# Products that nobody reads, placed in TensorE's waits around norms, in the routing and in two mixers

### What is the reference?

```python
def rms_norm(z, g):
    return z * lax.rsqrt(jnp.mean(z * z, axis=-1, keepdims=True) + EPS) * g

def even_layer(x, ...):                      # layer 0
    p = rms_norm(x, norm_pre_mix) @ w_in     # 1024 -> 2816
    ya = rwkv7_mix(p[..., :A_IN], *rwkv_p)   # 8 heads of 64
    yb = gmlp_mix(p[..., A_IN:], *gmlp_p)    # chunks of 128
    y = jnp.concatenate([ya, yb], axis=-1) @ w_out
    x = x + rms_norm(y, norm_post_mix)
    return x + rms_norm(swiglu(rms_norm(x, norm_pre_ffn), *ffn_p), norm_post_ffn)   # width 2816

def odd_layer(x, ...):                       # layer 1
    p = rms_norm(x, norm_pre_mix) @ w_in     # 1024 -> 2056
    yc = s5_mix(p[..., :C_WIDTH], *s5_p)     # 32 groups, 64 complex states
    yd = mamba2_mix(p[..., C_WIDTH:], *m2_p) # 8 heads of 64, chunks of 128
    y = jnp.concatenate([yc, yd], axis=-1) @ w_out
    x = x + rms_norm(y, norm_post_mix)
    # 8 experts of width 3584, the best 2 of each token
    return x + rms_norm(moe_swiglu(rms_norm(x, norm_pre_ffn), *moe_p), norm_post_ffn)
```

### What does the change do?

A new helper, `keep_busy`, multiplies the identity by the first columns of the constants, 512 or 256 of them in float32, into a PSUM bank whose content nobody reads before it is written anew. It is called ahead of the transposes of each norm (4, 10, 11 and 10 products) and behind them in norms 0 and 1 (6 and 4), once in the first mixer (7), three times in the second (24, 14 and 22 products of 256 columns), and three times in the routing (3, 2 and 3). All calls stand ahead of a wait of TensorE. Nothing is removed or moved, and no other engine's program changes.

```diff
--- before.py
+++ after.py
@@ -412,8 +412,14 @@
                     dve.tensor_tensor(dst[:, 1, ks, ts], xn[:, ks, ts], dst[:, 0, ks, ts].bitcast(F32),
                                       ALU.subtract).then_inc(xp_lo, 1)
-        def pe_norm(pe, k):
-
+        def keep_busy(pe, bank, products, cols=NB):
+
+            for _ in range(products):
+                pe.matmul(ps[:, bank, NB - cols:], ident, consts[:, 0:cols], start=True, stop=True)
+
+        def pe_norm(pe, k, before=0, after=0):
+
+            keep_busy(pe, 3, before)
             for c in range(NC):
                 pe.wait_ge(scaled, 2 * k + c + 1)
                 for q in range(2):
@@ -421,6 +427,7 @@
                         f = (4 * q + j) * P
                         last = pe.transpose(ps[:, 2 * c + q, j * P:(j + 1) * P], xs[:, c, f:f + P], ident)
                     last.then_inc(norm_t, 1)
+            keep_busy(pe, 7, after)
         def pe_out(pe, first, mixer, products=range(16)):
@@ -507,7 +514,7 @@
         def pe_mix0(pe):
             pe.wait_ge(s_init, 32)
-            pe_norm(pe, 0)
+            pe_norm(pe, 0, before=4, after=6)
             pe.wait_ge(xp_lo, 4)
             for n in range(IN_STEPS):
@@ -555,6 +562,7 @@
                     last = pe.transpose(ps[:, c, i * P:(i + 1) * P], pm[:, 8 + i, c * P:(c + 1) * P], ident)
                 last.then_inc(rows_done, 1)
+            keep_busy(pe, 7, 7)
             pe.wait_ge(wide_ready, 1)
             spread(pe, flat(knorm), 6).then_inc(spread_done, 1)
@@ -1045,7 +1053,7 @@
                 body(n, 0)
         def pe_ffn(pe):
-            pe_norm(pe, 1)
+            pe_norm(pe, 1, before=10, after=4)
             pe.wait_ge(xp_lo, 8)
             def step(n, r):
@@ -1255,7 +1263,7 @@
                 sp.dma_start(slot_tiles(s), w[:, :, s * NB:(s + 1) * NB]).then_inc(loaded[s], 16)
         def pe_mix1(pe):
-            pe_norm(pe, 2)
+            pe_norm(pe, 2, before=11)
             pe.wait_ge(xn_ready, 12)
             def in_job(job):
@@ -1316,6 +1324,7 @@
                                      w_small[:, 0, j, :], start=j == 0, stop=j == KT - 1)
             last.then_inc(dt_done, 1)
             bu(2)
+            keep_busy(pe, 4, 24, T)
             pe.wait_ge(p1_ready, 8)
             pe.wait_ge(xc_ready, 2)
@@ -1352,6 +1361,7 @@
             last.then_inc(jobs, 1)
             s5_y(1)
             bu(3)
+            keep_busy(pe, 5, 14, T)
             pe.wait_ge(seg_ready, 3)
             pe.wait_ge(ssd_dve, 3)
@@ -1369,6 +1379,7 @@
                                  xdec[:, g * T:(g + 1) * T], start=True, stop=True)
             last.then_inc(jobs, 1)
             s5_y(2)
+            keep_busy(pe, 5, 22, T)
             pe.wait_ge(mats1, 4)
             pe.wait_ge(ssd_act, 9)
@@ -1753,7 +1764,7 @@
                 sp.dma_start(out[c * P:(c + 1) * P, :], x_rows[:, c, :]).then_inc(out_done, 16)
         def pe_moe(pe):
-            pe_norm(pe, 3)
+            pe_norm(pe, 3, before=10)
             for c in range(NC):
                 pe.wait_ge(xn_ready, 14 + 2 * c)
                 for j in range(KT):
@@ -1761,12 +1772,14 @@
                                      w_small[:, 1, j, :], start=j == 0, stop=j == KT - 1)
             last.then_inc(logits_done, 1)
+            keep_busy(pe, 7, 3)
             pe.wait_ge(sel_ready, 1)
             for n, terms in enumerate(((("lt", 0),), (("one", 0), ("lt", 1)), (("one", 0), ("one", 1)))):
                 for i, (name, c) in enumerate(terms):
                     last = pe.matmul(ps[:, 5, n * NE:(n + 1) * NE], const(name), sel[:, c, :],
                                      start=i == 0, stop=i == len(terms) - 1)
             last.then_inc(ranks_done, 1)
+            keep_busy(pe, 7, 2)
             def gather(q, bank):
```

### Where does the old version spend its time?

One profiled execution on the slowest core, in us unless ns is written; L12 is line 12 of the kernel. 1 busy time (PEld: TensorE's weight loads), 2 busy tenths in 40 slices (PEclk: granted clock), 3 DMA queues, 4 the chain that ended last, 5 costly groups with the idle time before them and its releaser, 6 DMA issues.

```text
span 1723.1 us, 22014 instructions
## 1 busy us (share of the span) xinstructions
PE 1597.1 (93%) x8306; PEld 1335.9 (78%) x8306; DVE 1296.4 (75%) x1077; ACT 944.5 (55%) x730; POOL 174.6 (10%) x125
## 2 busy tenths in 40 slices
PE   6988997999797576999999999999999999999996
PEld 6968957999776444788788788788788888887885
DVE  4695436954346945788888888898888888898887
ACT  4431124343311212576777777777777777777775
POOL 0026208900012311000000000000000000000000
PEclk9978998999988787899999999999999999999998
DMA  9200016565602115599999999999999999999993
GB/s 349 99 13 1 1 49 238 166 203 186 195 13 80 43 54 203 172 377 338 341 376 338 342 368 337 349 365 343 339 373 336 345 374 326 355 374 324 358 367 121
DMA packets 189343, 427.74 MB, mean 248 GB/s; under 512 B 6897, under 2 KB 49009, under 8 KB 174962
## 3 DMA queue, kind: packets, MB, share of 16 engines
q1 hardware_dynamic: 188434, 424.44, 68.9%
q0 software_dynamic: 576, 2.10, 0.4%
q10 hardware_dynamic: 288, 0.59, 0.1%
HBM read 426.05 MB, written 1.05 MB: 248 GB/s over the span
## 4 chain that ended last, share of the span: by engine, by line
PE 85%; DVE 8%; issue 3%; ACT 2%; POOL 1%; DMA 0%; DVEq 0%; ACTq 0%; SPq 0%; POOLq 0%
PE ps L1813 36%; PE ps L1805 16%; PE ps L1075 7%; PE ps L1269 3%; PE ps L432 3%; PE ps L1063 3%; PE ps L522 3%; PE ps L1776 2%; PE ps L1783 2%; PE ps L1790 2%; PE ps L612 1%; PE ps L628 1%; PE ps L626 1%; ACT split L1689 1%; DVE split L1036 1%
## 5 line engine op out<-in xcount | busy, mean ns | idle before, releaser
L1695 DVE TENSOR_TENSOR split<-ring,split 128x2048 fp32r<-128x2048 f32 x339 | 775.9, 2291 | 142.3 <-ACT split L1689 141.5
L1689 ACT ACTIVATE split<-ring 128x2048 fp32r<-128x2048 f32 x339 | 649.7, 1919 | 268.5 <-PE ps L1813 169.5
L1813 PE MATMUL ps<-split,xg_parts 128*128 128x512 f32 x2688 | 645.3, 396 | 4.5 <-DVE xg_parts L1969 4.5
L1813 PEld LDWEIGHTS ps<-split,xg_parts 128*128 128x128 f32 x2688 | 502.6, 189 | 117.3 <-issue 15.3
L1805 PE MATMUL ps<-split,ht_parts 128*128 128x512 f32 x1344 | 316.5, 391 | 0.0
L1805 PEld LDWEIGHTS ps<-split,ht_parts 128*128 128x128 f32 x1344 | 250.6, 188 | 51.2
L1036 DVE TENSOR_TENSOR split<-ring,split 128x2048 fp32r<-128x2048 f32 x33 | 95.7, 2903 | 64.5 <-ACT split L1031 64.5
L1075 PE MATMUL ps<-xn_parts,split 128*128 128x256 f32 x1056 | 131.4, 287 | 4.5 <-DVE xn_parts L412 3.9
L1075 PEld LDWEIGHTS ps<-xn_parts,split 128*128 128x128 f32 x1056 | 130.5, 195 | 5.9 <-DVE xn_parts L412 4.1
L1031 ACT ACTIVATE split<-ring 128x2048 fp32r<-128x2048 f32 x33 | 63.2, 1915 | 117.8 <-PE ps L1075 79.8
L1063 PE MATMUL ps<-split,act_parts 128*128 128x512 f32 x264 | 61.8, 390 | 0.3 <-DVE split L1036 0.3
(11 more groups left out here) (362 smaller groups left out, 1478.7 us busy)
## 6 DMA issues: line engine op xcount, KB each, us to landing
ring<-l_moe_w_gate_dram SPq DMA_DIRECT2D x114, 1024.0 KB, 5.2
ring<-l_moe_w_up_dram SPq DMA_DIRECT2D x113, 1024.0 KB, 5.5
ring<-l_moe_w_down_dram SPq DMA_DIRECT2D x112, 1024.0 KB, 5.3
ring<-l_w_in_dram SPq DMA_DIRECT2D x19, 1024.0 KB, 8.3
ring<-l_ffn_w_gate_dram SPq DMA_DIRECT2D x11, 1024.0 KB, 5.2
ring<-l_ffn_w_up_dram SPq DMA_DIRECT2D x11, 1024.0 KB, 5.2
ring<-l_ffn_w_down_dram SPq DMA_DIRECT2D x11, 1024.0 KB, 4.9
ring<-l_w_out_dram SPq DMA_DIRECT2D x4, 2048.0 KB, 12.0
```

Of the source, the lines that this page charges most:

```text
L1689: act.activation(split[:, n % 3, 0, :], raw, ACT.Copy).then_inc(hi_ready, 1)
L1695: dve.tensor_tensor(split[:, n % 3, 1, :], raw, split[:, n % 3, 0, :].bitcast(F32), ALU.subtract).then_inc(lo_ready, 1)
L1813: last = pe.matmul(ps[:, 2 + 2 * (u % 2) + (kind == "up"), :], xg_parts[:, a, 4 * half + j, :], w[:, b, j, :], start=half == j == a == b == 0,
```

### How long did it take before?

| stretch | TensorE, from the trace | idle before it, us |
|---|---|---|
| norm 0 | transposes from 9.89, in-products from 19.02 us | 9.89 and 5.48 |
| first mixer, factors spread over heads | 97.25 us | 6.82 |
| norm 1 | transposes from 266.53, first products from 273.85 us | 9.26 and 3.88 |
| norm 2 | transposes from 475.61, in-products from 480.07 us | 10.55 and 0.78 |
| second mixer | transposes from 563.45 us | 12.15 |
| second mixer | products of line 1361 from 580.43 us | 1.81 |
| second mixer | products of line 1380 from 609.03 us | 11.39 |
| norm 3 | transposes from 670.47, router from 673.93 us | 10.03 and 0 |
| routing | ranks from 683.35, gather from 687.15, first expert products from 696.90 us | 2.58, 1.50 and 3.21 |

### What happened to the run time?

New time over old: 0.9898, so faster.

The kernel with the change takes 1707.56 us (median of 4 runs, 1706.97 to 1710.53), beside 1726.05 us for the kernel before in the same session: 18.5 us less by the medians. The measured ratio, which isn't quite the quotient of the medians, is 0.9898, 95% interval 0.9884 to 0.9912. The profiled execution has a span of 1705.9 us against 1723.1 us.

The account below looks back on a forecast made before the run. The prediction took TensorE, resuming at half clock after long waits, to bound the kernel nearly everywhere. Its terms came to 22.7 us together, less 2 us for overruns, giving a forecast of 1705 us, between 1698 and 1713.

Parts of the forecast that it names:

- A restart at half clock costs 2.4 us, and norms 1 and 2 give 3.4 us each.: Behind norms 1 and 2: the restart, about 2.4 us, and about 1 us of transposes, so 3.4 us each.
- The dummies fit their waits and take 0.87 us each.: In norm 2: 512-column dummies take about 0.87 us at full clock; 11 take 9.6 us and fit the 10.55 us wait.
- Norm 3 and the routing give 8 us of 11, as the clock may fall behind the router.: Transposes, router, gather, ranks and first expert products sum to 11 us; 8 taken, as the router may lose the clock again.
- Norm 0 gives 2.4 us and the first mixer 2.5.: Norm 0 gives its restart, 2.4 us; the first mixer about 2.5 us, as VectorE is busy beside TensorE.
- The second mixer gives 3 us.: Second mixer, mostly VectorE's: short TensorE pieces at half clock give about 4 us at most; 3 us taken.
- The experts follow at the same pace.: Behind the routing, the experts follow at the same pace, so the gain made ahead of them stays.
- The dummies don't hold the clock, and the kernel takes 1760 us: Dummies at 1.2 GHz take 1.75 us each, each norm loses some 8 us, kernel about 1760 us; chance of slower 0.03.

### Why was the prediction right, and which sizes were off?

The forecast was 1705 us (1698 to 1713); the kernel takes 1707.56 us where the one before takes 1726.05.

**The main cause is that TensorE, on the path almost everywhere, does its real work behind the waits at 2.4 instead of 1.2 GHz.** The mean granted clock went from 0.953 to 0.985, and the real instructions behind the waits came down to 0.53 to 0.57 of their length, near the ratio of the clocks: 16 transposes from 3.68 to 1.97 us, the router from 6.83 to 3.75 us, the gather from 6.54 to 3.73 us. With dummies of 8 columns in the same places TensorE was busy in most of the waits too, the clock fell to 0.5 behind norms 1, 2 and 3 all the same, and the time was 1725.30 us: the clock makes the gain, not filled waits. (Those dummies also overran norm 0's wait by 3.3 us, so that total isn't the clock's alone.)

- *"A restart at half clock costs 2.4 us, and norms 1 and 2 give 3.4 us each."* Right for norm 1, and for norm 2 in part. Norm 1 with the channel mixer behind it took 204.6 to 204.7 us in all three profiles with full-width dummies there and 207.8 to 208.1 us without: 3.2 us. Norm 2 itself fell from 15.0 to 13.8 us, and its in-products (the input products of the second mixer behind it) from 16.32 to 14.08 us, 3.5 us together. But only the first 1.2 us are surely the dummies': in six of the eight profiles without full-width dummies in norm 2 the in-products took 14.08 us too.
- *"The dummies fit their waits and take 0.87 us each."* Right where the clock was high: 9.61 us for 11. The working behind the 0.87, 25 halves of 256-column products in 5 us, gives 0.80 and not 0.87 us, so the size was right and its working was not. The three behind the router took 1.5 us each, as the prediction feared.
- *"Norm 3 and the routing give 8 us of 11, as the clock may fall behind the router."* The size was right, 8.7 us, and the reason half right. With the same dummies in this stretch but none in norm 0 and the mixers, the router itself ran at half clock, 6.84 us, and the stretch gave 4.5 us. Without its dummies, and with all others kept, it still was 2.7 us shorter than before and the kernel took 1710.46 us.
- *"Norm 0 gives 2.4 us and the first mixer 2.5."* Wrong, the step that failed: a term of 4.9 us in the sum. Up to the end of the first layer's output products the profiles of the two kernels show 0.7 us for both (257.3 against 256.5 us). Norm 0's dummies alone left the time at 1725.80 us, beside 1725.68. One profile each measures this stretch badly, though: with its code unchanged it took 257.3 to 262.0 us in five profiles, so how much of the 4.9 us is there stays open beyond what norm 0's run shows. In the whole change the four in front of its transposes took 6.42 us, so the in-products began at 20.36 us and not at 19.02. In the first mixer the clock was back at 0.5 while the spatial products ran, and in five other profiles, where they ended sooner, GpSimd's fills met VectorE's copies, which then took 7.1 us instead of 1.4.
- *"The second mixer gives 3 us."* Its stretch up to the gate product gave 4.7 us, of which 2.2 are the restart behind norm 2; the dummies are worth 2.3 us (136.2 us with them, and 138.5 in four of the profiles without, all with the in-products at 14.08 us). The gate product took back 1.3 us, 10.20 us instead of 8.86: behind a wait of 2.84 us in both kernels, the clock was 0.50 for its first 6 us, where before it was 0.53 for the first 3 and 0.90 for the next 3.
- *"The experts follow at the same pace."* Right: from the first expert product to the end 1023.3 us, with 5.75 of them for its first group; 1026.2 before, with 8.61.
- *"The dummies don't hold the clock, and the kernel takes 1760 us"*, the other side, didn't come true: the windows of norm 2 show 1.00 throughout.

By stretches the two profiles add up to 17.2 us: 0.7 in norm 0 and the first mixer, 3.2 in norm 1 and the channel mixer, 1.2 in norm 2, 4.7 in the second mixer less 1.3 at its gate product, and 8.7 from the last output products on. The forecast was 20.7 us.

What the prediction lacked is that the clock behind a wait isn't a function of the wait's length alone. Five kernels have no dummies from the last output products on, and the same idle times there of 10.0, 2.6, 1.5 and 3.2 us, the kernel before among them. Where this stretch began at 657.4, 660.4 or 661.5 us it took 1062.5 to 1062.7 us; where it began at 658.6 us (dummies in the mixers only) it took 1057.1, and at 647.9 us (the whole change without the dummies of this stretch) 1060.0. The kernel before with one more ScalarE instruction of 1.06 us in norm 3, and no dummy at all, has TensorE wait 11.1 us there, and the stretch takes 1057.1 us too. That kernel took 1720.74 us, 5.1 us less than the one before. So a part of the 18.5 us is likely where the change happened to put its stretches: 2.7 us of it came in this stretch even with its dummies left out. How large the whole of it is, and what about the moment decides, stays open. The parts don't settle it either: norms 1 to 3 and the routing alone give 11.5 us and the rest alone 8.6, 20.1 together beside the 18.5 measured, a difference within their intervals.

The Trainium skill says in "TensorE: Matmul & The Clock Gate", Part 1, that the clock gate is set by how busy TensorE has been recently and that its monitor "doesn't reset when your kernel starts", so that the point of the transition depends on where the first matmul falls. On the first the traces agree where TensorE sat idle: behind norm 2's wait the first window of in-products had a clock of 0.54, and 1.00 once the wait was filled with 512-column products. They differ where it was filled with 8-column products: the profile counts TensorE as busy for 4.00 of 4 us there, and the clock fell in that window, to a mean of 0.63. The measurement decides. The 5.1 us of the shifted kernel fit the second; that the monitor runs on freely was not itself measured.

### What carries over to other kernels?

Where TensorE is on the path and waits some microseconds for other engines, products of 512 columns that nobody reads, sized to end just before the wait does, gave back the restart at full clock (3.2 us at norm 1), while with 8-column ones in the same places the kernel took 1725.30 us, as without any. Where VectorE is on the path or another engine's wait hangs on TensorE, look first at what a faster TensorE will release. Judge each such place by its own profile rows at both clock levels, and check a gain of a few microseconds against a kernel that is only shifted by one small instruction: here that alone moved the time by 5.1 us.

### What did the runs show of the hardware that was not expected?

- The clock also fell, and stayed low, while TensorE was busy. Its mean was 0.63 in a window filled with 8-column products. In the first mixer of the kernel with dummies in norm 0 alone, TensorE went without a gap from 95.8 to 108.6 us, and the clock fell from 1.00 to 0.50 meanwhile, during the spatial products. Its windows:

```profile
100.00:103.00 3.00, 3.00 (x17) 2.11 (x15) 2.93 (x6) 1.04 (x2) 1.61 (x1) 1.00 0.00 0
103.00:106.00 3.00, 3.00 (x10) 2.11 (x10) 2.96 (x3) 0.00 (x0) 0.00 (x0) 0.54 0.00 0
106.00:109.00 3.00, 2.89 (x10) 1.93 (x10) 2.81 (x4) 0.31 (x1) 0.08 (x1) 0.50 0.00 0
```

  In the whole change it was 1.00 ahead of the spatial products, where TensorE waited 1.7 us, and 0.50 while these, each followed by a product with a single row of weights, kept TensorE busy for 5.00 of 5 us. The windows of the kernel after:

```profile
95.00:100.00 5.00, 3.03 (x19) 2.01 (x17) 4.86 (x15) 4.28 (x6) 0.00 (x0) 1.00 0.00 0
100.00:105.00 5.00, 4.44 (x15) 3.21 (x16) 4.90 (x8) 2.08 (x4) 2.39 (x1) 0.69 0.00 0
105.00:110.00 5.00, 5.00 (x15) 3.43 (x15) 4.81 (x5) 0.29 (x1) 0.00 (x0) 0.50 0.00 0
```

- In the first microseconds the recorded clock and the durations disagree: eight halves of dummy products took 6.42 us (1.6 us a product) in windows recorded at 1.00.
- Two copies of VectorE from SBUF to SBUF (64 x 1024, float32) took 1.41 us alone and 7.1 us when GpSimd's fills of SBUF began behind the first of them; with dummies in norm 0 alone one of the two took 6.38 us. It happened in five of the eleven profiles, among them three whose code up to there is that of the kernel before. The Trainium skill says in "SBUF — State Buffer", Who interferes with whom, that such a copy and a GpSimd instruction can contend for one shared pair of ports, and that the later one is blocked fully. The trace agrees that one of the two is blocked, and differs on which: the second copy's row starts 0.2 us before that of the first fill, and still the copy took some 6.4 us, about as long as twelve fills in a row (5.7 us), and ended after them.
